# Query weights sent early into empty buffers, a start loaded in smaller parts, and decay rows and FoX moved up in a fused decoder block on eight cores

**Trace summary.** How to read it: one execution, slowest core, us unless ns; L and a number is a source line. 1 busy time by engine, 2 the same in 40 slices (tenths; PEclk the granted TensorE clock), 3 DMA queues, 4 the chain that set the end, 5 groups by cost and what they waited for, 6 DMA issues and landing times.

```text
span 401.9 us, 5392 instructions; the slowest of 8 cores (395.7 to 401.9 us)
## 1 busy us (share of the span) xinstructions
PE 371.1 (92%) x1966; PEld 313.5 (78%) x1966; DVE 294.1 (73%) x386; ACT 244.1 (61%) x360; POOL 71.4 (18%) x84
## 2 busy tenths in 40 slices
PE   6699999999999959998997978989798999999996
PEld 6699999999955547787886766868576888888885
DVE  1755756645553697879867577988986999998893
ACT  2655554443451666666667468675557978787780
POOL 2305342963531100003006004000000000000000
PEclk9899999999999969999999889999989999999999
DMA  7980355438799999888679864399999999999301
GB/s 126 302 298 29 96 145 141 121 79 199 185 298 294 306 332 297 229 227 238 176 211 263 233 234 153 86 276 315 315 348 315 324 332 344 317 331 329 135 2 52
DMA packets 32278, 90.79 MB, mean 226 GB/s; under 512 B 3507, under 2 KB 5596, under 8 KB 31996
## 3 DMA queue, kind: packets, MB, share of 16 engines
q1 hardware_dynamic: 30284, 85.72, 71.2%
q10 hardware_dynamic: 1968, 4.72, 4.4%
HBM read 87.80 MB, written 2.11 MB: 224 GB/s over the span
## 4 chain that ended last, share of the span: by engine, by line
PE 64%; DVE 15%; DMA 10%; ACT 5%; issue 3%; POOL 2%; SPq 0%; ACTq 0%; DVEq 0%; POOLq 0%
PE psum L610 19%; PE psum L612 18%; PE psum L611 18%; DMA w_landed<-in_w_in 6%; DVE w_lo L1298 5%; PE psum L836 4%; ACT w_hi L1072 2%; DMA mem_t_landed<-in_mem_feat 2%; DMA xt_prev_landed<-in_x_feat 1%; PE psum L681 1%; DVE gates L1462 1%; DVE pt L1263 1%; PE psum L679 1%; PE psum L701 1%; DVE probs L1417 1%
## 5 line engine op out<-in xcount | busy, mean ns | idle before, releaser
L1298 DVE TENSOR_TENSOR w_lo<-w_landed,w_hi 128x1024 fp32r<-128x1024 f32 (+1 forms) x126 | 150.6, 1228 | 30.9 <-ACT w_hi L1072 29.9
L1072 ACT ACTIVATE w_hi<-w_landed 128x1024 fp32r<-128x1024 f32 (+1 forms) x126 | 130.2, 1061 | 38.3 <-DMA w_landed<-in_w_in 21.1
L610 PE MATMUL psum<-w_hi,xt_slot_hi 128*128 128x384 f32 x168 | 54.6, 325 | 0.0
L611 PE MATMUL psum<-w_lo,xt_slot_hi 128*128 128x384 f32 x168 | 53.8, 320 | 0.0
L612 PE MATMUL psum<-w_hi,xt_slot_lo 128*128 128x384 f32 x168 | 53.7, 319 | 0.0
L610 PE MATMUL psum<-w_hi,xt_own_hi 128*128 128x512 f32 (+3 forms) x80 | 31.1, 389 | 10.8 <-DVE w_lo L1298 9.5
L610 PEld LDWEIGHTS psum<-w_hi,xt_slot_hi 128*128 128x128 f32 x168 | 31.7, 189 | 0.3 <-issue 0.3
L611 PEld LDWEIGHTS psum<-w_lo,xt_slot_hi 128*128 128x128 f32 x168 | 31.7, 189 | 0.0
L612 PEld LDWEIGHTS psum<-w_hi,xt_slot_lo 128*128 128x128 f32 x168 | 31.7, 189 | 0.0
L612 PE MATMUL psum<-w_hi,xt_own_lo 128*128 128x512 f32 (+3 forms) x80 | 29.8, 373 | 0.0
L611 PE MATMUL psum<-w_lo,xt_own_hi 128*128 128x512 f32 (+3 forms) x80 | 29.8, 372 | 0.0
(11 more groups left out here) (248 smaller groups left out, 771.5 us busy)
## 6 DMA issues: line engine op xcount, KB each, us to landing
w_landed<-in_w_in SPq DMA_DIRECT2D x38, 512.0 KB, 12.4
w_landed<-in_w_mlp_up SPq DMA_DIRECT2D x32, 512.0 KB, 19.2
w_landed<-in_w_mlp_down SPq DMA_DIRECT2D x32, 512.0 KB, 19.9
w_landed<-in_w_in SPq DMA_DIRECT2D x8, 516.0 KB, 11.4
w_landed<-in_w_mem_kv SPq DMA_DIRECT2D x8, 512.0 KB, 5.5
w_landed<-in_w_out SPq DMA_DIRECT2D x8, 512.0 KB, 9.1
row_slot<-in_x_rows SPq DMA_DIRECT2D x7, 512.0 KB, 6.5
xt_slot_landed<-in_x_feat SPq DMA_DIRECT2D x6, 512.0 KB, 4.5
```

What stands on the lines that cost most here:

```text
L610: mm(out, a_hi, b_hi, start=first, stop=False)
L611: mm(out, a_hi, b_lo, start=False, stop=False)
L1072: copy = lambda out, src, **scale: nc.scalar.activation(out, src, ACT.Copy, **scale)
L1298: tt(lo, landed, hi.bitcast(F32), ALU.subtract).then_inc(w_lo_done, 1)
```

**Old kernel.**

| | before |
|---|---|
| median of 3 runs | 413.68 us (404.71 to 420.7) |
| profiled execution | 403.66 us, span of its slowest core 401.9 us |
| PE, DVE, ACT, POOL busy | 92%, 73%, 61%, 18% |
| DMA | 90.79 MB, mean 226 GB/s |
| TensorE idle before its first projection matmul (13.71 us), after the warm-up | 5.08 us |
| TensorE's waits, 140 to 240 us: w_lo (L1298); mem_t_lo (L1475); dup (L1341); probs (L1187); gates (L1462) | 4.4; 3.1; 2.3; 1.5; 1.3 us |
| granted TensorE clock 15 to 20; 20 to 140 in any stretch; 220 to 240 us | 0.80; 1.00; 0.83 |

**Reference program.**

```python
h = rmsnorm(x, g_mix)
qa, ka, va, qf, kf, vf, fl, qm, gl = split(h @ w_in)
# A: sliding window of 128, 8 query heads and 2 key heads of 64, sinks, relative bias
ya = swa_attention(rms(qa), rms(ka), va, sinks, rel_bias) @ w_o_swa
# F (FoX): 8 heads of 64, scores + sum of log f between key and query, causal
log_f = log_sigmoid(fl + b_forget)
yf = forgetting_attention(rms(qf), rms(kf), vf, log_f) @ w_o_fox
# M: 4 heads of 128 into 256 memory tokens
mk, mv = split(rmsnorm(mem, g_mem) @ w_mem_kv)
ym = memory_attention(rms(qm), rms(mk), mv) @ w_o_mem
g = sigmoid(gl + b_gate)                      # three gates of 1024
x = x + (g[0] * ya + g[1] * yf + g[2] * ym) @ w_out
u = square(relu(rmsnorm(x, g_mlp) @ w_mlp_up))    # 1024 -> 4096
x = x + u @ w_mlp_down
```

**Patch.**

- Four query pieces are loaded, before the last block's `kv`, into four rooms that are empty by then (`EARLY`: raw_late, raw_q, q_hi, gate_bias); the rooms are given back later. One place more of the sixteen holds a high half (`HI_PLACES`).
- The first tokens come in four parts of two rows of features for each of the first two blocks instead of two parts of four; the first two parts are issued on ScalarE's queue. The first weight comes and is split in two parts, 384 columns and the rest. The warm-up has 30 matmuls instead of 36.
- The decay rows of FoX stand after `qa 3` instead of `qm 3`, the second head's copy apart after `qm 1`; FoX starts at gate piece (0, 0) instead of (0, 3). The steps between it and the memory branch (turns, duplicates, earlier tokens, memory loads, gate biases) are placed anew.
- Row blocks are squared in another order, small tensors needed late are loaded later, two tables of Exp are loaded ahead by a dummy activation, and gate biases are waited for by half.

```diff
--- before.py
+++ after.py
@@ -70,13 +70,15 @@
 SLOTS = 8
-WARM = 36
+WARM = 30
 PLACES = 2 * SLOTS
...
          "o_tok", "oT_fox", "oT0", "oT1", "gate0", "gate2", "merged")
+EARLY = ("raw_late", "raw_q", "q_hi", "gate_bias")
@@ -133,34 +135,45 @@
 AFTER = {
-    ("qf", 1): [SPLIT, ("decay_e",)],
-    ("qf", 2): [SPLIT, ("dup", 7)],
-    ("qa", 0): [SPLIT, ("decay_u",), ("raw", J_QF), ("decay_f",), ("turn", "job", 7), ("ssq", J_QF)],
-    ("qa", 2): [SPLIT, ("decay_mm",)],
-    ("qm", 0): [SPLIT, ("dup", J_QF), ("raw", J_QA)],
-    ("qm", 3): [("decay_rows",), SPLIT, ("lay_keys", 0), ("turn", "job", J_QF)],
-    ("gate", 0, 0): [SPLIT, ("lay_keys", 1)],
-    ("gate", 0, 1): [SPLIT, ("raw", J_QM)],
-    ("gate", 1, 3): [SPLIT, ("load_prev",)],
-    ("gate", 1, 5): [SPLIT, ("prev_gain",), ("ssq", J_QA), ("x_prev",)],
-    ("gate", 1, 7): [("dup", J_QA), SPLIT],
-    ("gate", 2, 3): [SPLIT, ("load_mem",)],
-    ("gate", 2, 4): [SPLIT, ("values", 7), ("mem_gain", 0), ("load_bias",)],
-    ("gate", 2, 5): [SPLIT, ("out", 7), ("turn", "job", J_QA), ("mem_gain", 1)],
-    ("gate", 2, 6): [SPLIT, ("turn", "oT", 1), ("mem", 0), ("ssq", J_QM)],
-    ("gate", 2, 7): [SPLIT, ("gate_out", 2)],
-    ("swakv", 0): [("mem", 1), ("dup", J_QM), ("sigmoid", 1), ("room", "fox_k7")],
-    ("swakv", 1): [SPLIT, SPLIT, ("raw", J_KA), ("swav",)],
-    ("memk", 0): [SPLIT, ("ssq", J_KA), ("sigmoid", 0), ("room", "gate_bias"), ("room", "raw_q")],
-    ("memk", 1): [SPLIT, ("turn", "job", J_QM), ("dup", J_KA), ("bias_mask",), ("sigmoid", 2)],
+    ("qf", 0): [],
+    ("qf", 1): [("decay_e",)],
+    ("qf", 2): [("dup", 7), SPLIT],
+    ("qf", 3): [],
+    ("qa", 0): [("decay_u",), ("raw", J_QF), ("decay_f",), ("turn", "job", 7), ("ssq", J_QF), SPLIT],
+    ("qa", 1): [SPLIT, ("lay_keys", 0), ("lay_keys", 1), ("gate_bias",)],
+    ("qa", 2): [("decay_mm",), ("dup", J_QF)],
+    ("qa", 3): [("decay_rows",)],
+    ("qm", 0): [("turn", "job", J_QF), ("raw", J_QA), SPLIT],
+    ("qm", 1): [("decay_second",), SPLIT],
+    ("qm", 2): [],
+    ("qm", 3): [],
+    ("gate", 0, 0): [("raw", J_QM), SPLIT],
+    ("gate", 0, 7): [("gate_out", 0), SPLIT],
+    ("gate", 1, 0): [SPLIT, ("load_prev",)],
+    ("gate", 1, 3): [SPLIT, ("ssq", J_QA)],
+    ("gate", 1, 4): [SPLIT, ("prev_gain",)],
+    ("gate", 1, 5): [SPLIT, ("dup", J_QA)],
+    ("gate", 1, 6): [SPLIT, ("load_mem",)],
+    ("gate", 1, 7): [("gate_out", 1), SPLIT, ("load_bias",)],
+    ("gate", 2, 1): [SPLIT, ("turn", "job", J_QA), ("values", 7), ("ssq", J_QM)],
+    ("gate", 2, 2): [SPLIT, ("out", 7), ("x_prev",), ("mem_gain", 0)],
+    ("gate", 2, 3): [SPLIT, ("turn", "oT", 1), ("dup", J_QM), ("mem_gain", 1)],
+    ("gate", 2, 4): [SPLIT, ("mem", 0)],
+    ("gate", 2, 5): [SPLIT, ("turn", "job", J_QM), ("mem", 1)],
+    ("gate", 2, 6): [SPLIT, ("sigmoid", 1), ("sigmoid", 0)],
+    ("gate", 2, 7): [("gate_out", 2), SPLIT],
+    ("swakv", 0): [SPLIT, ("bias_mask",), ("room", "fox_k7")],
+    ("swakv", 1): [SPLIT, ("raw", J_KA), ("swav",)],
+    ("memk", 0): [SPLIT, ("ssq", J_KA), ("sigmoid", 2), ("room", "gate_bias"), ("room", "raw_q")],
+    ("memk", 1): [SPLIT, ("dup", J_KA)],
     ("memk", 2): [SPLIT, ("turn", "job", J_KA)],
...
     ("memv", 3): [SPLIT, ("memv",), ("scores", 10), ("turn", "probs", 9), ("room", "raw_late"), ("room", "q_hi"), ("room", "q_lo"), ("room", "mem_hi"), ("room", "mem_lo")],
-    ("wo", 1, 0, 0): [SPLIT, ("values", 9), SPLIT, ("out", 9)],
-    ("wo", 1, 0, 1): [("exp", 10), ("turn", "oT", 0), ("merge", 1, 0), ("turn", "probs", 10)],
+    ("wo", 1, 0, 0): [SPLIT, ("values", 9), ("out", 9)],
+    ("wo", 1, 0, 1): [("exp", 10), ("turn", "oT", 0), ("merge", 1, 0), SPLIT, ("turn", "probs", 10)],
     ("wo", 0, 0, 1): [SPLIT, ("merge", 0, 0)],
@@ -192,26 +205,19 @@
 def fox_steps(n):
-    s, odd = divmod(n - PIECES.index(("gate", 0, 3)), 2)
+    s, odd = divmod(n - PIECES.index(("gate", 0, 0)), 2)
     if not 0 <= s <= FOX_H or (odd and s == FOX_H):
...
         return [("exp", s)] + ([("lay_keys", s + 2)] if s + 2 < FOX_H else []) + ([("values", s - 1)] if s else []), []
-    end = []
-    if s >= 2:
-        end.append(("out", s - 2))
-    if s in (2, 6):
-        end.append(("gate_out", s // 4))
-    if s:
-        end.append(("turn", "probs", s - 1))
-    return end, [("scores", s)] if s < FOX_H else []
+    return ([("out", s - 2)] if s >= 2 else []) + ([("turn", "probs", s - 1)] if s else []), [("scores", s)] if s < FOX_H else []
 def make_timeline():
-    tl = [("warm",), ("x", 0, 0), ("split", 0), ("x", 1, 0), ("split", 1), ("split", 2)]
+    tl = [("warm",), ("x", 0, 0), ("split", 0), ("x", 1, 0), ("split", 1), ("x", 0, 1), ("x", 1, 1), ("split", 2)]
     for k in range(5):
-        tl += [("kv", 0, k), ("kv", 1, k)] + ([] if k else [("x", 0, 1), ("x", 1, 1)]) + [("split", k + 3)]
+        tl += [("kv", 0, k), ("kv", 1, k)] + ([] if k not in (0, 2) else [("x", 0, 2 + k // 2), ("x", 1, 2 + k // 2)]) + [("split", k + 3)]
     tl += [("rows", 0), ("rows", 1), ("bias_prep",), ("x", 2), ("rows", 2), ("kv", 0, 5), ("kv", 0, 6), ("kv", 0, 7), ("kvout", 0), ("ssq", 0)]
@@ -227,12 +233,15 @@
     for j in range(2, NB):
-        beside = {0: [("turn", "job", j - 2), ("ssq", j - 1)], 2: [("rows", j + 1), ("x", j + 1)], 4: [("dup", j - 1)], 7: [("kvout", j)]}
+        beside = {0: [("turn", "job", j - 2), ("ssq", j - 1)], 2: [("rows", max(j + 1, 2 * j - 3)), ("x", j + 1)], 4: [("dup", j - 1)], 7: [("kvout", j)]}
+        if j in (4, 5):
+            beside[5] = [("rows", 2 * j - 2)]
         if j == 2:
...
         if j == NB - 1:
-            beside = {0: [("turn", "job", 5), ("ssq", 6), ("rows", 8)], 1: [("x_whole",)], 2: [("rows", 9)], 3: [("dup", 6)], 4: [SPLIT],
-                      5: [("aug_heads",), SPLIT], 6: [SPLIT, ("turn", "job", 6)], 7: [SPLIT, ("kvout", 7), ("ssq", 7)]}
+            beside = {0: [("turn", "job", 5), ("ssq", 6)], 1: [("x_whole",)], 3: [("dup", 6)], 5: [("aug_heads",)],
+                      6: [("turn", "job", 6)], 7: [SPLIT] * len(WHOLE) + [("kvout", 7), ("ssq", 7)]}
+            tl += [("early", room) for room in EARLY]
         for k in range(KD):
@@ -251,12 +260,12 @@
 TIMELINE = make_timeline()
-HI_PLACES = 5
+HI_PLACES = 6
 def allot_places():
-    landed, high, high_after, loads = {}, {}, {}, {}
+    landed, high, high_after, loads, lent = {}, {}, {}, {}, set()
     for k in range(SLOTS):
@@ -271,18 +280,21 @@
         elif what == "use":
-            free.append(landed[a[0]])
+            if a[0] not in lent:
+                free.append(landed[a[0]])
             if a[0] in high:
                 free_hi.append((high[a[0]], a[0]))
-        elif what == "room":
+        elif what in ("early", "room"):
             free.append(PLACES + ROOMS.index(a[0]))
+            if what == "early":
+                lent.add(n)
         elif what == "split" and a[0] >= SLOTS and a[0] not in WHOLE:
...
             n += 1
-    assert n == len(PIECES)
+    assert n == len(PIECES) and len(lent) == len(EARLY)
     return landed, high, high_after, loads
...
@@ -624,9 +638,11 @@
                             pe.wait_ge(t_lo, last_unit("job", J_QF))
-                            pe.wait_ge(dec_rows, 7)
+                            pe.wait_ge(dec_rows, 6)
                             pe.wait_ge(aug_done, 1)
                             pe.wait_ge(raw_done, J_QM + 1)
+                        if s == 1:
+                            pe.wait_ge(dec_rows, 7)
                         pe.wait_ge(keys_laid[s % 2], 16 * (s // 2 + 1))
@@ -701,12 +717,11 @@
                         b, k = a
-                        if k == 0:
-                            if b:
-                                pe.wait_ge(gate_biased, 2 * b)
-                            else:
-                                pe.wait_ge(raw_done, J_QA + 1)
+                        if k == 0 and b == 0:
+                            pe.wait_ge(raw_done, J_QA + 1)
                         for half in range(2):
+                            if k == 0 and b:
+                                pe.wait_ge(gate_biased, 2 * (b - 1) + half + 1)
                             last = three(psum[:, half, :], *own(k), *weights(n, half * BANK, BANK), k == 0, k == KD - 1)
...
@@ -795,6 +810,10 @@
                         for i, (lo, hi) in enumerate(((0, 384), (384, 768), (768, KV_W))):
+                            if j == 0 and k == 0 and i == 0:
+                                pe.wait_ge(w_first_lo, 1)
+                            if j == 0 and k == 0 and i == 1:
+                                wait_split(pe, 0)
                             last = three(psum[:, 3 * (j % 2) + i, 0:hi - lo], *own(k, xt(j)), *weights(k, lo, hi - lo), k == 0, k == KD - 1)
...
@@ -882,25 +907,28 @@
                 sp.dma_start(vecs[:], io["vectors"]).then_inc(vecs_landed, 16)
-                for n in range(SLOTS):
-                    if n in (0, 3):
-
-                        for j in range(2):
-                            ks = X_PART[n // 3]
```

(87 more changed lines are left out.)

**After the run.** Faster: a run takes 2.6% less time than it did.

Time over time before is 0.9742 (95% interval 0.9703 to 0.9781), 2.6% faster. The medians of all executions are 394.37 us after and 409.19 us before (four each); the profiled execution took 392.91 us (before 403.66), its slowest core 390.8 us (before 401.9). TensorE is busy 365.5 us where it was 371.1: about half of the 11 us is idle time gone, the other half the same matmuls in less time.

A forecast was written before the change was run, and what follows sets the result against it. TensorE, busy 92% of the span, was taken to bound the kernel. Terms of 5, 6 and 3 us sum to 14, taking the profiled 403.66 us to 390; 393 was predicted because the median before was higher (413.68), range 385 to 405.

The forecast's parts named there:

- The start: First projection matmul, after 5.08 us idle: smaller first parts on two queues land near 7 us; 5 us, slow matmuls included.
- The 4.4 us wait at 140 us and the early pieces: At 140 us: decay rows moved into the query phase, four pieces loaded early; 4.4 us wait plus 1.6 us clock, 6 us.
- third step: 160 to 240 us: TensorE's waits on loads of earlier tokens and memory, tasks spread anew; 3 us.
- the decay rows cost nothing once moved: Decay rows, 4.2 us in the two longest steps alone, cost nothing in the query phase, where VectorE has room.
- the early pieces worth 6.7 us of their own: DMA full around 140 us, 0.65 in 80 to 100: four early 0.52 MB pieces put about 6.7 us of transfer there.
- The clock behind that wait: Stretch at 140 us, running at clock 0.83: 1.6 us gained, beside the 4.4 us wait.
- 160 us and later: 160 to 240 us: load waits of TensorE, 3.1 us the longest, clock 0.83 around it; tasks spread anew, 3 us.
- The rival: 140 to 160 us: FoX sooner crowds VectorE, wait returns piecewise, only the start kept; about 408 us, no separate chance given.

**Why the time came out near the forecast although its reasons did not.**

The main cause: the new order of steps in the gate, FoX and memory stages, with each gate piece halved one step further ahead, which needs the sixth place for high halves. With that order and six places, and the four early pieces left out (the first halvings put behind the decay steps), the kernel ran at 0.9731 of the time before; the whole change ran at 0.9742. With everything changed but only five places it ran at 1.0216, slower than before; with the old order and all else changed, six places too, at 0.9919. So the order without the place is a loss, the rest without the order is worth 3.3 us, and order and place together are worth all of it (the new start stayed in that run; put back by itself in another it cost nothing: 0.9738). Two things in this are not separated: no run has the old order of tasks with pieces halved one step further ahead, nor the new order of tasks without that step.

What the order did to TensorE: on average over the eight cores it was idle 5.3 us less (25.8 to 20.5) and lost 6.4 us less at the lower level of its clock (9.2 to 2.8; mean granted clock 0.977 to 0.993). The stages named below are those of TensorE's own work, by the median of the cores: query pieces, gate pieces with FoX, memory pieces, output projections.

- **The start, 5 us forecast: this step failed; it brought about 1 us.** The forecast took the second part of the first weight for early and only the second weight for fixed. On the slowest core the first product did come at 9.48 instead of 13.71 us, but the rest of the first weight landed at 11.63 us (the whole of it before: 11.32) and TensorE stood 3.31 us more. At 13.55 us it was three products ahead, no more. The cores differ: the first query matmul came at 112.1 to 113.9 us before and at 109.9 to 115.0 us after, 1.2 us sooner by the median and later than any before on the slowest core. With the old start put back the ratio is the same, 0.9738. The Trainium skill (DMA: Bandwidth & Descriptors, Issuing engines are not separate DMA queues) says that transfers issued from several engines run on the same 16 DMA engines and save only issue time. The trace agrees as far as it goes: with two queues the DMA share in 10 to 15 us is 1.03 on the slowest core, full as it was with one (0.99).
- **The 4.4 us wait at 140 us and the early pieces, 6 us forecast: this failed in size and in mechanism.** Query and gate stages together went from 107.6 to 103.3 us, 4.3 us. About 3 us of that is the wait for the memory tokens, which the forecast counted in its third step, so little over 1 us is left for this one. That the decay rows cost nothing once moved failed: the query pieces took 4.0 us longer (22.8 to 26.8), as TensorE now waits 2.3 us there for a duplicate and 0.5 us for the decay logs, and does 1.1 us of transposes that stood behind the query pieces before. Moved alone, in the kernel before, the rows exchanged the 4.4 us wait for one of 3.7 us on the copy of the keys. That full transfers made the early pieces worth 6.7 us of their own failed too: with the new order, and its first halvings put later, the gain is whole without them, and ScalarE waits only 0.7 us for weights. A DMA share of 1.02 showed busy queues, not how much time hung on them. What the early pieces do is let the first gate halvings stand before the decay logs; left out without moving those, the query stage took 33.7 instead of 26.8 us.
- **The clock behind that wait, 1.6 of those 6 us: left open.** The forecast gives no row for 1.6 us; 20 us at a clock of 0.83 are 3.4 us of matmul time. Sixteen dummy transposes in the wait left the time as it was (1.0004), but they took away only 0.6 of the 2.6 us that the lower level cost there, too little to see. With the decay rows moved alone the clock stayed at 1.00 between 140 and 160 us on six of eight cores and the gate stage was 1.9 us shorter on average, with only 0.5 us less idle time. That is one execution, in which the waits moved too.
- **160 us and later, 3 us forecast: the term that was too small.** The memory stage went from 46.3 to 40.6 us and the output projections from 35.9 to 34.4, 7.2 us in all, on top of the 3.1 us wait for the memory tokens gone before it. Before the change, 218 to 242 us of core 7 held a 2.3 us wait for a duplicate inside this stage, and these rows (stretch, its us; busy us and instructions of PE, PEld, DVE, ACT, POOL; granted clock, DMA share, GB/s):

```profile
222.00:226.00 4.00, 4.00 (x12) 3.17 (x11) 4.00 (x6) 2.16 (x6) 0.00 (x0) 0.60 0.99 321
...
234.00:238.00 4.00, 3.48 (x13) 2.84 (x14) 3.94 (x6) 2.11 (x4) 0.00 (x0) 0.68 0.87 300
238.00:242.00 4.00, 4.00 (x21) 3.41 (x20) 1.85 (x8) 2.46 (x4) 0.00 (x0) 0.89 0.27 85
```

  A clock of 0.60, 0.68 and 0.89 over 4 us each is 3.2 + 2.6 + 0.9 = 6.7 us at the lower of the two levels (1.2 GHz), so 3.3 us of matmul time lost, behind a 3.1 us and a 2.3 us wait of TensorE. After the change the clock is 1.00 in all of these. 2.3 + 3.3 is 5.6 us, the 5.7 us that the stage gained. Here the clock does cost, and the kernel before shows it within one execution. Its memory stage took 43.6 us on the two cores whose clock stayed at 1.00 (2 and 5) and 46.0 to 46.7 us on the five that had 6.8 us at the lower level (0, 1, 3, 6 and 7), with 5.0 to 5.2 us of idle time on all seven. The stage on core 2, then on core 7, columns as above:

```profile
220.00:263.60 43.60, 38.34 (x213) 31.41 (x213) 34.03 (x64) 30.31 (x63) 5.35 (x6) 1.00 0.69 217
221.60:268.30 46.70, 41.44 (x212) 33.64 (x213) 33.99 (x64) 30.95 (x64) 5.36 (x6) 0.93 0.63 188
```

  The 1.5 us of the output projections are clock as well: TensorE's idle time there is 3.7 us before and after, but the clock fell to the lower level on seven cores before and on two after.
- **The rival**, FoX three pieces sooner crowding VectorE and bringing the wait back piece by piece, did not come with six places (VectorE 17.79 of 20 us in 140 to 160, was 18.43). With five places short waits did come back piece by piece, though through ScalarE: it waited 21 times for TensorE's piece, and the kernel ran at 1.0216.

The total, 14 us forecast and about 10.5 us measured (0.0258 of 403 to 409 us, the medians of before), came out near by luck: the first two steps, 11 us forecast, brought little over 2 us, and the last, 3 us forecast, about 10. The 393 us came near the median of 394.37 because 3 us were added to the 390 of the sum. What the earlier loads of tables, the gate waits by half and the other order of row blocks are worth by themselves was not run; they were in every run named here but the two built on the kernel before, the one with the transposes and the one with the decay rows moved alone.

**What to carry to other kernels.**

Full transfers did not bound this stretch, so before counting bytes sent ahead as time, look whether that engine's own waits name the transfer, and whether what waits for it has slack. In a kernel whose engines walk one list, how far ahead a buffer is filled and how many buffers there are must change together; here, one step further ahead with one place too few turned a gain of 2.6% into a loss of about 2%. And moving one blocking task uncovers the next one, so take the waits of a stage together, as the order here did, or expect an exchange. Count the clock as well: of the gain here, more was matmul time at full clock than idle time gone.

**What the runs showed of the hardware that was not expected.**

- The clock's fall had its full price where matmuls stood back to back: in one execution of the kernel before, the memory stage took 43.6 us on two cores at clock 1.00 and 46.0 to 46.7 us on five cores with 6.8 us at the lower level, with 5.0 to 5.2 us of idle time on all of them. In 140 to 160 us, where VectorE was busy nearly throughout, its price stays open.
- A wait of TensorE did not always bring a fall of the clock. Before, it fell behind the wait for the memory tokens on the six cores where that took 2.1 to 4.3 us, and not on the two where it took 1.3 and 1.7 us. After the change, a wait of 2.3 us among the query pieces was followed by a fall on two of the eight cores; on the slowest, waits of 2.3, 2.2 and 1.6 us between 105 and 245 us left the clock at 1.00.
- With the first weight in two parts on a queue and the first tokens on another, the last of it landed at 11.63 us on the slowest core, against 11.32 us in one part on one queue.
